# Norms between large products taken in halves of the tokens, and a context norm moved beside products

## The edit

The four chains are replaced by `seam`. In a seam, the last weight blocks of the product that ends and the first two of the one that starts are multiplied by 256 tokens at a time: first half, then second half. Two half results of neighbouring tiles share a bank. The squares' sums, roots, residual and modulation are made for each half by itself; the roots stay in the PSUM bank of the sum (`finish_rstd` with no destination). The sum of the squares of x is made wholly on TensorE with `ones`, through three buffers (`square_place`); it was half on GpSimd. GpSimd no longer adds the last square of y. The `w_lo` part of the second block of the product that starts is made by VectorE for `up0`, `glu10` and `q2`. The first two vector-matrix blocks that are fed beside the MLP come one step later. In the second block, the context's transposes, squares and modulation are spread over the 32 steps of `q2`'s second group.

```diff
...
@@ -148,6 +149,7 @@
...
         for step in MLP_ORDER:
             q = int(step[-1])
...
@@ -414,6 +416,8 @@
                 n_split += 1
         split_keys = [key for key, _, is_split in plan if is_split]
+        split_by_vector = [(key, 0, 1) for key in (*(f"up0_{l}" for l in range(DEPTH)), "glu10", "q2")]
         read_by = {}
...
+        def square_place(n):
+            return (ssum, sq_ring[1], sq_ring[0])[n % 3]
+        def half_of(bank, s):
...
+            def finish_half(c, s):
+                bank = ("sum_square", c)
+                ps = banks.of[bank] if s else banks.take(bank, (res_prod, (c, DT - 1, 1)))
+                if s:
+                    pe.wait_ge(*res_prod.at(c, DT - 1, 0))
+                pe.wait_ge(*sq_added.at(c, "post", DT - 2, s))
+                pe.e.matmul(ps[:, HALF[s]], ones[:, :], ssum[:, HALF[s]], start=True, stop=False)
+                pe.wait_ge(*squared.at(c, "post", DT - 1, s))
+                pe.e.matmul(ps[:, HALF[s]], ones[:, :], sq_ring[1][:, HALF[s]], start=False, stop=True).then_inc(
+                    full.mark(*bank, s), 1)
+                if s:
+                    banks.release(bank)
+            def square_half(c, n, s):
+                bank = ("mean_square", c)
+                ps = banks.take(bank, (h_tmp, (c, DT - 1, 1))) if (n, s) == (1, 0) else banks.of[bank]
+                if s:
+                    pe.wait_ge(*h_tmp.at(c, DT - 1, 0))
+                for i in (n - 1, n):
+                    pe.wait_ge(*squared.at(c, i, s))
+                    m = pe.e.matmul(ps[:, HALF[s]], ones[:, :], square_place(i)[:, HALF[s]], start=i == 0, stop=i == DT - 1)
+                    m.then_inc(full.mark(*bank, s) if i == DT - 1 else sq_read.mark(c, i, s), 1)
+                if (n, s) == (DT - 1, 1):
+                    banks.release(bank)
+            def seam(c, last, c2, first, beside=None):
+                key, kt, rhs, bank, drained = last
+                n_kh = kt // 4
+                def half(ps, blk, m, k, operand, s, start, stop):
+                    hi, lo, ready = operand
+                    pe.wait_ge(*ready)
+                    return three(ps, slot_of[blk], 512 * k + P * m, hi[:, HALF[s]], lo[:, HALF[s]], start, stop)
+                def take_pairs(s):
+                    return [banks.take((*bank(n), s), drained(n + 1, s)) for n in (4, 6)]
+                pair = [take_pairs(0), take_pairs(1) if n_kh > 2 else None]
+                for kh in range(n_kh - 2):
+                    blk = (key, 1, kh)
+                    feed.drop(blk)
+                    block_ready(blk)
+                    for m in range(4):
+                        for s in range(2):
+                            for k in range(4):
+                                mm = half(pair[s][m // 2][:, HALF[m % 2]], blk, m, k, rhs(4 * kh + k), s,
+                                          kh == 0 and k == 0 and m % 2 == 0, False)
+                    read_by[blk] = block_read, blk
+                    mm.then_inc(block_read.mark(*blk), 1)
+                beside_b = {(0, 1): [(finish_half, c, 0)], (1, 0): [(square_half, c2, 1, 0)],
+                            (1, 1): [(square_half, c2, 3, 0)],
+                            (1, 2): [(square_half, c2, 5, 0), (square_half, c2, 7, 0)]}
+                for j in range(2):
+                    kh = n_kh - 2 + j
+                    blk = (key, 1, kh)
+                    feed.drop(blk)
+                    for two in range(2):
+                        block_ready(blk, [two])
+                        for m in range(4):
+                            for k in (2 * two, 2 * two + 1):
+                                mm = half(pair[0][m // 2][:, HALF[m % 2]], blk, m, k, rhs(4 * kh + k), 0,
+                                          kh == 0 and k == 0 and m % 2 == 0, j == 1 and k == 3)
+                            if j and two and m % 2:
+                                mm.then_inc(banks.close((*bank(4 + m - 1), 0)), 1)
+                if pair[1] is None:
+                    pair[1] = take_pairs(1)
+                for j in range(2):
+                    kh = n_kh - 2 + j
+                    blk = (key, 1, kh)
+                    for m in range(4):
+                        for do, *which in beside_b.get((j, m), ()):
+                            do(*which)
+                        for k in range(4):
+                            mm = half(pair[1][m // 2][:, HALF[m % 2]], blk, m, k, rhs(4 * kh + k), 1,
+                                      kh == 0 and k == 0 and m % 2 == 0, j == 1 and k == 3)
+                        if j and m % 2:
+                            mm.then_inc(banks.close((*bank(4 + m - 1), 1)), 1)
+                    if j == 0:
+                        read_by[blk] = block_read, blk
+                        mm.then_inc(block_read.mark(*blk), 1)
+                    else:
+                        read_by[blk] = full, (*bank(6), 1)
+                key, rhs, bank, drained = first
+                ps = [banks.take(bank(m), drained(m)) for m in range(4)]
+                beside_a = {(0, 2, 0): (finish_half, c, 1), (1, 1, 0): (square_half, c2, 1, 1),
+                            (1, 2, 0): (square_half, c2, 3, 1), (1, 3, 0): (square_half, c2, 5, 1),
+                            (1, 3, 2): (square_half, c2, 7, 1)}
+                for j in range(2):
+                    blk = (key, 0, j)
+                    feed.drop(blk)
+                    for k in range(4):
+                        block_ready(blk, [k // 2])
+                        for m in range(4):
+                            if (j, k, m) in beside_a:
+                                do, *which = beside_a[j, k, m]
+                                do(*which)
+                            half(ps[m][:, HALF[0]], blk, m, k, rhs(4 * j + k, 0), 0, j == 0 and k == 0,
+                                 j == 1 and k == 3)
+                blk = (key, 0, 0)
+                for k in range(4):
+                    for m in range(4):
+                        mm = half(ps[m][:, HALF[1]], blk, m, k, rhs(k, 1), 1, k == 0, False)
+                read_by[blk] = block_read, blk
+                mm.then_inc(block_read.mark(*blk), 1)
+                blk = (key, 0, 1)
+                for m in range(4):
+                    if m and beside:
+                        beside(m - 1)
+                    for k in range(4):
+                        mm = half(ps[m][:, HALF[1]], blk, m, k, rhs(4 + k, 1), 1, False, k == 3)
+                    mm.then_inc(banks.close(bank(m)), 1)
+                read_by[blk] = full, bank(3)
+                feed.ahead()
+                if beside:
+                    beside(3)
             def head(l, hd, step):
                 r = hd % 2
...
@@ -807,23 +961,31 @@
                             next(steps)
                 for _ in steps:
                     pass
-                for _ in w_out(1):
-                    pass
-                finish_square(c)
                 c = f"mlp{l}"
-                mean_square(c)
                 h = h_tile(c)
+                seam(f"mix{l}", (f"w_out{l}", 2 * DT, mixed, lambda n: ("w_out", l, n),
+                                 lambda n, s: (y_copied, (f"mix{l}", n, s))),
+                     c, (f"up0_{l}", h, lambda n: ("up", l, 0, n), lambda n: (f_ready, (l, 0, n))))
+                def f_tile(q):
+                    return lambda k: (f1[q % 2][k][0][:, :], f1[q % 2][k][1][:, :], f_ready.at(l, q, k))
...
@@ -909,21 +1065,27 @@
                 def hc(k):
                     return hc_hi[k][:, :], hc_lo[k][:, :], hc_ready.at(k)
-                rotated("q2", 0, q_steps(0))
-                for f in range(DT):
-                    ps = banks.take(("ctx_t", f), ((ctx_even, ctx_odd)[f % 2], (f,)))
-                    pe.wait_ge(*ctx_landed.at())
-                    for j in range(CTX // P):
-                        m = pe.e.transpose(ps[:, j * P:(j + 1) * P], c_tok[:, j, f * P:(f + 1) * P], ident[:, :])
-                    m.then_inc(banks.close(("ctx_t", f)), 1)
-                ps = banks.take(("ctx_square",), (rstd_ln, ("ctx",)))
-                for n in range(DT):
-                    pe.wait_ge(*csq_done.at(n))
-                    m = pe.e.matmul(ps[:, 0:CTX], ones[:, :], csq[n % 2][:, :], start=n == 0, stop=n == DT - 1)
-                    if n < DT - 1:
-                        m.then_inc(sq_read.mark("ctx", n), 1)
-                m.then_inc(banks.close(("ctx_square",)), 1)
-                rotated("q2", 1, q_steps(1))
+                def context(n):
+                    if n < DT:
+                        ps = banks.take(("ctx_t", n), ((ctx_even, ctx_odd)[n % 2], (n,)))
+                        pe.wait_ge(*ctx_landed.at())
+                        for j in range(CTX // P):
+                            m = pe.e.transpose(ps[:, j * P:(j + 1) * P], c_tok[:, j, n * P:(n + 1) * P], ident[:, :])
+                        m.then_inc(banks.close(("ctx_t", n)), 1)
+                    elif 12 <= n < 12 + DT:
```

(203 more changed lines are left out.)

268 lines of the change are left out of this document (155 added, 113 removed).

## The computation

```python
def rms_norm(u, g):                                   # per token, over the 1024 features
    return u * rsqrt(mean(u * u, axis=-1) + EPS) * g

for l in range(2):                                    # first block, T = 512 tokens, D = 1024
    h = rms_norm(x, g_pre_mix[l]) * (1 + sc_mix) + sh_mix
    y = mixer(h, w_in[l], ..., w_out[l])              # ends with (T x 2048) @ w_out
    x = x + gt_mix * rms_norm(y, g_post_mix[l])
    h = rms_norm(x, g_pre_mlp[l]) * (1 + sc_mlp) + sh_mlp
    f = square(relu(h @ w_ff1[l])) @ w_ff2[l]
    x = x + gt_mlp * rms_norm(f, g_post_mlp[l])

h  = rms_norm(x, pre_g) * (1 + sc) + sh               # second block
hc = rms_norm(ctx, pre_g) * (1 + sc_c) + sh_c         # 256 context tokens
parts = split(h @ w_in)                               # q, k, v, gates ...
q, k, v = rope(parts[4]), rope(parts[5]), parts[6]
k_c, v_c = split(hc @ w_in[:, K_OFF:V_END])
...
```

## Baseline

| | before |
|---|---|
| median of 3 executions | 2648.16 us (2647.52 to 2648.18) |
| the profiled execution, its own time | 2647.85 us |
| its span | 2646.5 us |
| PE busy | 2416.2 us (91%) |
| DVE busy | 1000.4 us (38%) |
| ACT busy | 1009.6 us (38%) |
| POOL busy | 1116.5 us (42%) |
| mean granted TensorE clock | 0.949 |
| chain of waits that ended last | PE 77%, DVE 10%, ACT 7%, POOL 2%, issue 2%, DMA 1% |

### One profiled run, no edit

One profiled execution on the slowest core, in us unless ns is written; L12 is line 12 of the kernel. 1 busy time (PEld: TensorE's weight loads), 2 busy tenths in 40 slices (PEclk: granted clock), 3 DMA queues, 4 the chain that ended last, 5 costly groups with the idle time before them and its releaser, 6 DMA issues.

```text
span 2646.5 us, 28684 instructions
## 1 busy us (share of the span) xinstructions
PE 2416.2 (91%) x11181; PEld 1848.8 (70%) x11181; DVE 1000.4 (38%) x1872; ACT 1009.6 (38%) x1651; POOL 1116.5 (42%) x616
## 2 busy tenths in 40 slices
PE   5999889799999989987989999996999898999997
PEld 2777647577777758764756777784788666888886
DVE  1678852231112169985213111214221582203322
ACT  2335564333323232556434332324222573322323
POOL 1347724333334534773443343353442322444443
PEclk7999989899999989998989999997999998999998
DMA  6544301244553323220133443332222111343331
GB/s 215 193 159 151 104 1 58 85 159 159 168 177 133 96 96 93 84 64 17 48 96 103 136 131 119 116 96 88 64 67 63 45 25 46 98 128 96 95 96 48
DMA packets 166678, 265.72 MB, mean 100 GB/s; under 512 B 28304, under 2 KB 52368, under 8 KB 166544
## 3 DMA queue, kind: packets, MB, share of 16 engines
q1 hardware_dynamic: 158192, 249.54, 29.6%
q10 hardware_dynamic: 8352, 14.35, 1.6%
HBM read 255.46 MB, written 8.39 MB: 100 GB/s over the span
## 4 chain that ended last, share of the span: by engine, by line
PE 77%; DVE 10%; ACT 7%; POOL 2%; issue 2%; DMA 1%; SPq 0%; DVEq 0%; ACTq 0%
PE bank L571 23%; PE bank L573 22%; PE bank L572 22%; DVE bank L1751 3%; DVE acc L1777 2%; PE bank L541 2%; DVE y L1656 1%; POOL w_lo L2122 1%; PE bank L860 1%; POOL conv_acc L2168 1%; DVE x_all L1650 1%; PE bank L846 1%; PE bank L553 1%; PE bank L836 1%; DMA w_raw<-in_w_ada 1%
## 5 line engine op out<-in xcount | busy, mean ns | idle before, releaser
L2122 POOL TENSOR_TENSOR w_lo<-w_raw,w_hi 128x1024 fp32r<-128x1024 f32 x344 | 815.4, 2392 | 1065.2 <-ACT w_hi L1043 1064.6
L571 PE MATMUL bank<-h_hi,w_lo 128*128 128x512 f32 x1728 | 697.7, 404 | 52.7 <-POOL w_lo L2122 24.4
L573 PE MATMUL bank<-h_hi,w_hi 128*128 128x512 f32 x1728 | 679.5, 393 | 0.0
L572 PE MATMUL bank<-h_lo,w_hi 128*128 128x512 f32 x1728 | 679.3, 393 | 0.0
L1043 ACT ACTIVATE w_hi<-w_raw 128x1024 fp32r<-128x1024 f32 x344 | 341.7, 1041 | 840.6 <-PE bank L573 811.3
L571 PEld LDWEIGHTS bank<-h_hi,w_lo 128*128 128x128 f32 x1728 | 328.0, 190 | 178.1 <-issue 101.4
L573 PEld LDWEIGHTS bank<-h_hi,w_hi 128*128 128x128 f32 x1728 | 328.1, 190 | 70.9
L572 PEld LDWEIGHTS bank<-h_lo,w_hi 128*128 128x128 f32 x1728 | 329.0, 190 | 66.4 <-issue 3.1
L1751 DVE SCALAR_TENSOR_TENSOR bank<-a_pad,params,bank 128x512 f32<-128x512 f32 x406 | 276.0, 754 | 1.9
L571 PE MATMUL bank<-f_hi,w_lo 128*128 128x512 f32 x512 | 203.9, 398 | 7.7 <-DVE columns L1596 7.7
L573 PE MATMUL bank<-f_hi,w_hi 128*128 128x512 f32 x512 | 201.1, 393 | 0.0
(11 more groups left out here) (287 smaller groups left out, 3223.7 us busy)
## 6 DMA issues: line engine op xcount, KB each, us to landing
w_raw<-in_w_ff SPq DMA_DIRECT2D x128, 512.0 KB, 4.3
w_raw<-in_w_in SPq DMA_DIRECT2D x112, 512.0 KB, 3.7
w_raw<-in_w_ada SPq DMA_DIRECT2D x96, 512.0 KB, 4.8
w_raw<-in_w_in SPq DMA_DIRECT2D x64, 256.0 KB, 3.1
w_raw<-in_w_out SPq DMA_DIRECT2D x32, 512.0 KB, 3.8
w_raw<-in_w_mod SPq DMA_DIRECT2D x24, 512.0 KB, 5.7
x_spill<-x_all ACTq DMA_DIRECT2D x3, 2048.0 KB, 10.3
x_old<-x_spill ACTq DMA_DIRECT2D x2, 2048.0 KB, 9.1
```

What stands on the lines that cost most here:

```text
L571: pe.e.matmul(ps, w_lo[t][:, c0:c0 + P], hi, start=first, stop=False, skip_group_check=True)
L572: pe.e.matmul(ps, w_hi[t][:, c0:c0 + P], lo, start=False, stop=False, skip_group_check=True)
L573: return pe.e.matmul(ps, w_hi[t][:, c0:c0 + P], hi, start=False, stop=last, skip_group_check=True)
L2122: pool.e.tensor_tensor(w_lo[t][:, place], raw[s][:, 0:size], w_hi[t][:, place].bitcast(F32), ALU.subtract).then_inc(raw_free[s], 1)
```

## Measured

New time over old: 0.9864, so faster.

| | before | after |
|---|---|---|
| median | 2647.84 us (2645.26 to 2648.18, 4 runs) | 2610.14 us (2606.55 to 2618.55, 4 runs) |
| ratio to before | | 0.9864, 95% interval 0.9839 to 0.9890 |
| the profiled execution, its own time | 2647.85 us | 2612.12 us |
| its span | 2646.5 us | 2610.8 us |

The account below looks back on a forecast made before the run. TensorE was taken to bound the kernel except in the stretches that the change touches. From 2648 us, 88 off for four seams, 15 off for the context's norm and 5 back for late weight splits gave 2550 us, range 2524 to 2584 us.

Parts of the forecast that it names:

- a seam still costs about 10 us: In each of four seams: stalls leave about 10 us of 32 us, so 22 us saved, 88 us in four.
- The stalls, about 10 us: In each seam: 1 to 2 us at the first sum of x's squares, about 8 us around the second half's.
- The price of halving: In each seam: 192 to 288 matmuls split into 256 columns, 0.11 us each, add 1 to 3 us.
- What remains exposed is VectorE's own chain: In each seam: VectorE's 32 operations, two evacuations and a weight split, about 33 us, beside TensorE's products.
- VectorE's halved operations: In the seams' norms: a half operation takes 481 ns, a full one 747 ns, so halving adds 29% work.
- The context's norm, 15 us: At the context's norm: an empty stretch of 23.5 us with 5 us of real TensorE work; about 15 us saved.
- Late weights, 5 us given back: Behind the seams: weight splits come late, where both slots come free late, and give back about 5 us.
- The clock: Behind the first seam's gap: TensorE runs 24 us at a granted clock of 0.89, costing 2.6 us; other seams alike.

## Afterwards

### Why the prediction was wrong

The prediction was 2550 us, 98 us faster: 88 us from the four seams, 15 us from the context's norm, less 5 us given back by late weights. The direction held; the measured gain is 36 us. A seam is the place where one large product ends, the norms follow and the next large product starts; in each trace, TensorE's time in the four seams was divided into its waits, the sums of squares and the large products.

**The main cause of the measured outcome.** The seams overlap: while one half of the tokens is normed, TensorE multiplies the other half. In the traces its waits in the four seams fell from 73.6 to 38.5 us. The sums of squares fell from 46.9 to 30.5 us, although TensorE now also sums what GpSimd summed before, because hardly any of them run at a fallen clock any more: an instruction of a sum over 512 columns lasted 1061 ns at the median before, 592 ns at the shortest. The products took 17.9 us more. That is 33 us, and the context's stretch gave 4 us more. With the context's move made alone the kernel took 0.9992 of the time before (0.9977 to 1.0007), and with the products halved alone it was 1.0044 (1.0021 to 1.0067), so the gain needs the norms in halves beside the halved products. No run tells apart what came with them: the weight split moved to VectorE, the sums moved from GpSimd to TensorE, and the vector-matrix products one step later.

**The step that failed: "a seam still costs about 10 us".** It counted stalls and left out TensorE's own work between and around the large products. The waits are 9.6 us per seam. The sums of squares take another 7.6 us per seam in TensorE's queue, and the products run 8.4 us over their undisturbed pace. So a seam costs 26 us beyond its bare products, not 10. The old cost was read rightly at 32 us (34 us by the traces), but 12 us of it were sums, which had to be made in the new order too: not empty time that overlap could remove. The row from which the prediction took the 29 us of the first gap (501 to 530) shows this: TensorE busy for 13.39 us of them, 12 of its 18 instructions sums, the others products at the ends. The saving was 8 us per seam instead of 22.

**The stalls, about 10 us: the size met, in part by luck.** Waits for the norms' own chain (squares, sums and the modulated `h_lo`) fell from 63.0 to 22.4 us over the four seams, 5.6 us each. The other 16.2 us of waits are of kinds that this step didn't count: rotation constants 5.5 us, `w_lo` from GpSimd 4.5 us, columns of the modulation 3.8 us, `q2`'s rotation 2.3 us.

**The price of halving: "1 to 3 us per seam", stated but missing from the sum.** Measured alone, it is 9.6 us in the seams' trace, 2.4 us each (12.9 us, 3.2 us each, in the products alone). It was sized about rightly, and should have been subtracted. Of the 33.5 us that the products of after run over their undisturbed pace, about 10 us are this: 0.120 us per half in place of 0.114. Another 6.4 us fall on the 33 products right behind a run of sums at the full clock, 8.4 us on the products at the lower clock, and the rest on products at a wait or next to other work. In the timeline of TensorE in after, the product behind a run of sums starts the next after 0.31 us instead of 0.12 us:

```profile
921.21 1.89 PE L707 MATMUL bank<-tmp,ones 128*128 128x256 f32 x8
922.75 0.47 PE L598 MATMUL bank<-f_hi,w_lo 128*128 128x256 f32 x1
923.06 0.28 PE L599 MATMUL bank<-f_lo,w_hi 128*128 128x256 f32 x1
923.18 0.28 PE L600 MATMUL bank<-f_hi,w_hi 128*128 128x256 f32 x1
```

**"What remains exposed is VectorE's own chain" held in part.** With the sums of x's squares left out (and with them ScalarE's waits for them), the seams gave 10.6 us although TensorE was relieved of 21 us of sums; with the addition of the old x left out, they gave at most 9.2 us although VectorE's chain lost 22 us (64 additions of 0.34 us); with both left out 24.3 us. Neither is the limit by itself. The chain runs through TensorE's in-order queue: in the first seam the last tile of x was there at 531.4, the sum of its squares at 536.4. Products stood between the sums, and ScalarE could not make the last squares sooner, since their three buffers are free only when TensorE has summed what they hold; in the four seams it waited 20.5 us for that. The chain there also passes VectorE's split of a weight block, which takes 2.4 us in each seam. How the 105 us of remaining cost divide between these was not settled further; no run changed the places of the sums, the number of buffers or the place of the split. With both the sums and the additions left out, the seams still cost 20 us each beyond bare products.

**VectorE's halved operations: right.** A halved operation of 481 ns was read from the context's and 476 ns was measured, against 747 ns whole: 64% of the time for half the tokens, which by these two durations is some 0.2 us that doesn't shrink. The Trainium skill describes such a cost in "VectorE: DVE Perf Modes", section "The TRN2 errata — SBUF-src ops pay a fixed extra latency per instruction": operations that read from SBUF take a fixed time more for each instruction, whatever its size. By that rule halving can't halve the chain; the trace agrees (476 of 747 ns).

**The context's norm, 15 us: wrong.** The 23.5 us from 1844.0 to 1867.5 were called one more empty stretch with 5 us of real work. The row itself said 81 instructions and 18.66 us busy at a clock of 0.93. TensorE had gone on with products at 1853.8; only 10 us were transposes, sums and waits, and part of them had to stay. In the traces the move gave 2.6 us alone and 4.2 us within the whole change.

**Late weights, 5 us given back: too large.** TensorE's waits for `w_lo` from GpSimd were 25.8 us in the whole execution before and 27.2 us after.

**Not foreseen: the rotation constants.** GpSimd makes the constants of the rotation for q behind its share of the last seam. Before, that fell into the gap; after, TensorE waited 5.54 us for them, which is why the fourth seam gave 4.6 us where the others gave 8 to 10. With the constants made at the start of the program that seam took 136.5 instead of 142.1 us.

**The clock: sized rightly before, and not wholly won back.** The prediction counted 2.6 us per seam for products at the lower clock behind the gap. In the trace of before such products cost 10.5 us over the four seams, which is that size. They still cost 8.4 us in after, and 4.5 us in the kernel with the rotation constants made early. In the old gap of the first seam, 501 to 530, the granted clock was 0.62; over the same chain in after, 500.6 to 550.4, it was 0.97:

```profile
500.60:550.40 49.80, 44.41 (x318) 42.13 (x317) 30.18 (x71) 29.35 (x61) 11.87 (x8) 0.97 0.16 45
```

The Trainium skill says in "TensorE: Matmul & The Clock Gate", section "What's actually happening", that the throttled clock is the default state and that activity releases it; the trace agrees (0.62 in the gap, 0.97 with products in it). The clock still fell to 1.2 GHz once in that seam, after a wait of 2.64 us: 12 half products took 0.21 us each instead of 0.12 us, 1.1 us in all.

### What to carry to other kernels

Before pricing an overlap, divide the gap on the bounding engine into waits and that engine's own small work: only the waits can be filled, and the small work stays in its queue, now among large products. When a dependent chain is cut in halves and laid beside products, its small products go into the same in-order queue, so their places, and the buffers that they free, decide when the chain goes on; here the last sum was whole 5 us after the last tile that it needs. And see what else sat in the gap unseen on other engines: constants, loads and transfers that cost nothing there may become the last to end.

### What the runs showed of the hardware

A product of 256 columns in the seams starts the next after 0.120 us, 0.006 us more than half of the 0.2277 us of one with 512 columns, though each loads its 128x128 weights anew (PEld is busy 135 of 162 us in the first seam after): the loads stay all but hidden at half the columns. What does show is the change from sums with `ones` back to products: 0.19 us more for the first product behind each run of sums. The sums are also dearer at the fallen clock: the instructions of the 512-column sums lasted 0.59 us at the shortest in the whole execution before, and 1.06 us at the median, as most stood in the old seams.
